# Decoder layer with 64 experts: slot product, samples' spread and slot indices moved within an expert pair

**Trace summary.** How to read it: one execution, slowest core, us unless ns; L and a number is a source line. 1 busy time by engine, 2 the same in 40 slices (tenths; PEclk the granted TensorE clock), 3 DMA queues, 4 the chain that set the end, 5 groups by cost and what they waited for, 6 DMA issues and landing times.

```text
span 980.9 us, 15000 instructions
## 1 busy us (share of the span) xinstructions
PE 952.3 (97%) x5200; PEld 533.7 (54%) x5201; DVE 563.2 (57%) x1404; ACT 203.6 (21%) x418; POOL 102.6 (10%) x76
## 2 busy tenths in 40 slices
PE   6999999999999999999989999999999999999997
PEld 2488867544547778888753443443444344344343
DVE  2613322468754010123746788788878778878764
ACT  3311231335435100002511111111111111111111
POOL 0100010100000000000112122122112212211100
PEclk9999999999999999999999999999999999999999
DMA  8995469756655384535689999999999999999993
GB/s 311 419 415 216 180 220 308 217 155 165 164 150 250 148 338 190 214 128 214 231 304 422 423 425 427 422 423 426 425 425 425 425 424 423 426 425 425 424 426 144
DMA packets 54608, 311.97 MB, mean 318 GB/s; under 512 B 9018, under 2 KB 28506, under 8 KB 33426
## 3 DMA queue, kind: packets, MB, share of 16 engines
q1 hardware_dynamic: 48338, 297.28, 76.4%
q0 software_dynamic: 5904, 12.79, 3.7%
q10 hardware_dynamic: 304, 1.08, 0.3%
HBM read 315.80 MB, written 3.95 MB: 326 GB/s over the span
## 4 chain that ended last, share of the span: by engine, by line
PE 72%; DMA 16%; SPq 5%; DVE 3%; issue 2%; ACT 0%; DVEq 0%; ACTq 0%
PE bank L843 43%; PE pA L843 18%; DMA ring<-in_w_e_gu 13%; PE pB L843 5%; PE pC L843 4%; SPq L486 3%; DMA ring<-in_w_ada 2%; PE pD L843 2%; SPq L530 1%; SPq L525 1%; DMA pT<-in_poolT 1%; PE pA L1408 0%; DVE xT L2464 0%; DVE hT L2337 0%; DMA ring<-in_poolT 0%
## 5 line engine op out<-in xcount | busy, mean ns | idle before, releaser
L843 PE MATMUL pA<-ring,qT 128*64 128x512 f32 x976 | 228.7, 596 | 6.1 <-DMA ring<-in_w_e_gu 5.8
L2447 DVE STREAM_TRANSPOSE qT<-xs 32x256 f32<-32x256 f32 x480 | 209.2, 436 | 7.6
L843 PE MATMUL bank<-hT,ring 128*128 128x264 f32 (+1 forms) x832 | 189.8, 388 | 2.3 <-ACTq L1717 2.3
L843 PEld LDWEIGHTS bank<-hT,ring 128*128 128x128 f32 (+1 forms) x832 | 154.2, 189 | 33.3 <-issue 7.4
L843 PEld LDWEIGHTS pA<-ring,qT 128*64 128x64 f32 x976 | 69.9, 137 | 137.6 <-issue 120.1
L815 POOL DMA_INDIRECT xs<-h_rows,idx x32 | 80.6, 2518 | 370.2 <-DVE idx L2427 274.4
L843 PE MATMUL bank<-wuk,ring 128*128 128x512 f32 x192 | 86.3, 597 | 0.0
L843 PE MATMUL bank<-pT 128*128 128x256 bf16 (+1 forms) x499 | 85.4, 273 | 0.2 <-issue 0.2
L843 PE MATMUL bank<-pT,vtok 128*128 128x256 bf16 (+1 forms) x264 | 71.8, 281 | 0.0
L843 PE MATMUL pB<-ring,oaT 128*64 128x512 f32 x240 | 62.0, 605 | 0.0
L843 PE MATMUL pC<-ring,oaT 128*64 128x512 f32 x240 | 60.3, 592 | 0.0
(11 more groups left out here) (356 smaller groups left out, 926.1 us busy)
## 6 DMA issues: line engine op xcount, KB each, us to landing
ring<-in_w_e_gu SPq DMA_DIRECT2D x59, 2048.0 KB, 20.8
ring<-in_w_e_dn SPq DMA_DIRECT2D x34, 1024.0 KB, 17.0
ring<-in_w_e_dn SPq DMA_DIRECT2D x13, 2048.0 KB, 19.1
ring<-in_poolT SPq DMA_DIRECT2D x64, 208.0 KB, 2.7
ring<-in_w_ada SPq DMA_DIRECT2D x12, 1024.0 KB, 11.2
ring<-in_w_bg SPq DMA_DIRECT2D x4, 3072.0 KB, 10.9
ring<-in_w_mix SPq DMA_DIRECT2D x5, 2048.0 KB, 14.9
ring<-in_w_ada SPq DMA_DIRECT2D x4, 2048.0 KB, 14.5
```

The source lines that it names most:

```text
L843: return nc.tensor.matmul(out, lhsT, rhs, start=start, stop=stop)
L2447: last = V.transpose(xTs[32 * j:32 * j + 32, q % 2, :, 32 * a:32 * a + 32], src[32 * a:32 * a + 32, j])
```

**Timings so far.**

- time, median of 3: 981.63 us (981.01 to 982.12)
- profiled execution, its own time: 982.78 us
- span of the profile: 980.9 us
- TensorE busy: 952.3 us (97%)
- VectorE busy: 563.2 us (57%)
- DMA, mean: 318 GB/s over the span
- DMA from 560 to 920 us: 424 to 426 GB/s

**Reference program.**

```
gates = sigmoid_topk_gates(hb, w_router, b_router)       # 64 experts, top 8
a = einsum('td,edf->tef', hb, w_e_gate)                  # D_EXPERT = 256, f32 weights
b = einsum('td,edf->tef', hb, w_e_up)
routed = einsum('tef,efd->td', silu(a) * b * gates[..., None], w_e_down)
shared = (silu(hb @ w_sh_gate) * (hb @ w_sh_up)) @ w_sh_down
x = x + g_f * (routed + shared)
```

**Change tried.**

`pick` and `posT` become 128 rows high, with rows 64 to 127 zeroed once, so that the slot product contracts over 128 rows. On TensorE the product for pair p+2 moves from ahead of the up products to behind them, just ahead of the spread (except in pair 0). The samples' spread moves behind the second half of the prompt's spread (except in the last pair), and its third part, which went into column groups 0 and 1 at 512 columns, now goes into all four groups at 256 columns each. On VectorE `index` and `pick_experts` move from the head of the pair to behind the product that makes the activation (except in pair 0), so behind `rests`, `gate_column` and the first six transposes.

```diff
-        posT = ksq[0:E, 0, 0:NT // 2].bitcast(BF16)
-        pick = ksq[0:E, 0, NT // 2:NT // 2 + P].bitcast(BF16).rearrange("p (a c) -> p a c", a=2)
+        posT = ksq[:, 0, 0:NT // 2].bitcast(BF16)
+        pick = ksq[:, 0, NT // 2:NT // 2 + P].bitcast(BF16).rearrange("p (a c) -> p a c", a=2)
...
             def spread_samples(q, i):
-                pe.wait_ge(s["low"], turn(i, 2 * q + 2, 2))
-                for x, part_y in enumerate(parts_y):
+                for x in range(2):
                     for hf in range(2):
-                        g = 32 * ((2 * x + hf) % 4)
-                        last = mm(pD[g:g + 32, :], gm[q % 4][:, NP_:GW], part_y[:, hf * 512:(hf + 1) * 512], False,
-                                  q == NPAIR - 2 and x > 0)
+                        g = 32 * (2 * x + hf)
+                        mm(pD[g:g + 32, :], gm[q % 4][:, NP_:GW], parts_y[x][:, hf * 512:(hf + 1) * 512], False, False)
+                for x in range(2):
+                    for hf in range(2):
+                        g, c = 32 * (2 * x + hf), hf * 512 + x * 256
+                        last = mm(pD[g:g + 32, x * 256:(x + 1) * 256], gm[q % 4][:, NP_:GW], parts_y[2][:, c:c + 256], False,
+                                  q == NPAIR - 2)
...
             def pair(p, i=None):                      # TensorE
-                if p + 2 < NPAIR:
-                    slots(p + 2, i)
+                if p == 0:
+                    slots(2, i)
                 up(p, i)
                 if p == 0:
                     shared_down(range(4, 8))
                     tokens_tr(1)
+                if p and p + 2 < NPAIR:
+                    slots(p + 2, i)
                 if p:
+                    pe.wait_ge(s["low"], turn(i, 2 * p, 2))
+                if p == NPAIR - 1:
                     spread_samples(p - 1, i)
+                if p:
                     spread(p - 1, i, range(4))
                 act_tr(p, i)
                 if p:
                     spread(p - 1, i, range(4, 8))
+                if p and p < NPAIR - 1:
+                    spread_samples(p - 1, i)
                 if p == NPAIR - 1:
                     samples_tr()
                 down(p, i)
...
             V.memset(posm, 0.0)
+            V.memset(ksq[E:P, 0, 0:NT // 2 + P], 0.0)
...
             def pair(p, i=None):                      # VectorE
-                if p + 2 < NPAIR:
-                    index(p + 2, i)
-                if p + 3 < NPAIR:
-                    pick_experts(p + 3, i)
+                if p == 0:
+                    index(2, i)
+                    pick_experts(3, i)
                 if p:
                     rests(p - 1, i)
...
                 V.scalar_tensor_tensor(out=act_s, in0=silu_s, scalar=gcol[:, p % 2:p % 2 + 1], in1=pA[:, FE:2 * FE],
                                        op0=ALU.mult, op1=ALU.mult).then_inc(s["act_s"], 1)
+                if p and p + 2 < NPAIR:
+                    index(p + 2, i)
+                if p and p + 3 < NPAIR:
+                    pick_experts(p + 3, i)
```

More of the change, by code:

```diff
@@ L2310, in pick_experts @@
                 for x in range(2):
-                    last = V.tensor_scalar(pick[:, q % 2, CAP * x:CAP * (x + 1)], ones[0:E, 0:CAP],
+                    last = V.tensor_scalar(pick[0:E, q % 2, CAP * x:CAP * (x + 1)], ones[0:E, 0:CAP],
                                            ident[0:E, bass.ds(e + x, 1)], None, ALU.mult)
@@ L2400, in _ @@
             t = fulls(n)
-            link(V.tensor_copy(posT, t[0:E, 0:NT]))
+            link(V.tensor_copy(posT[0:E], t[0:E, 0:NT]))
             dve.sem_inc(free[n % 4], 1)
```

**Estimate beforehand.** It took the weight stream (424 to 426 GB/s) and TensorE (14.3 us a turn) as close limits before, then a gather loop costing 1.2 to 1.3 us a pair, about +35 us: 1016 us, 80% range 979 to 1062.

**After the run.** Change in run time: +3.0%.

The kernel after takes 1010.75 us (median of 4, 1009.91 to 1012.7) against 981.57 us before: a ratio of 1.0296, 95% interval 1.0283 to 1.0309. It is 29.2 us slower. The profiled execution has a span of 1010.8 us.

What follows compares the result with a forecast made beforehand.

Steps and rivals of the forecast that it cites:

- TensorE's saving: Expert pairs, slot product and samples' spread: 0.3 us a pair, under 10 us in all, mostly hidden behind the weight stream.
- about 4 us to spare: Gather before the change: lands near 749.3, ahead of the next gate column at about 753.5.
- The loop's fixed part: Activation, indices, gather, activation: all of the 17.7 us loop except the gather's landing, median 12.0 us.
- How much the landing would shorten: Gather's landing in longer turns: from a median 12.0 us to about 10 us, as the weight stream pauses.
- the pauses that the prediction had in mind: Weight stream: once turns exceed its need, the ring fills, it pauses and the gather has the queues more to itself.
- The sum: Over 28 pairs: 1.2 to 1.3 us a pair on average, about +35 us, giving 1016 us.
- the shortened loop of 15.7 us: Activation to activation through the gather, with a landing of about 10 us, against a TensorE turn of 14.3 us.
- unshortened loop of 17.7 us: The same loop with the landing unchanged: TensorE waits some 3 us a pair, 85 to 90 us over 28 pairs.

**Why the prediction was right.**

**The cause of the 29 us.** The move of the slot indices on VectorE makes the kernel slower, because it closes a loop through the indirect gather. The gather takes 9.7 us to land (median) and its issue waits for the indices. Once these stand behind the activation, they also stand behind the gate column and the six transposes that wait for the gather before. One turn of indices, gather, gate column, transposes, activation, indices takes 15.5 us on average, where the weight stream and TensorE need 14.5. 28 turns give 29 us. With VectorE's move alone in the old kernel the time was 1010.39 us, that of the full change; with the full change but the gather reading indices that were ready a pair earlier it was 980.75 us, against 981.92 of before.

**That TensorE's saving is small and hidden: right, and the size was too large.** The prediction put it at 0.3 us a pair. With TensorE's new operands and samples' spread alone a turn without waits fell from 14.3 to 14.2 us, and that kernel took 981.38 us, no different from before; with the slot product's new place too it is 14.1 us, 0.2 us less than before. The weights already came at 424 GB/s, and what TensorE saved it spent waiting for them. Padding the slot product to 128 rows brought nothing where it stood (0.22 us both times); its new place, beside products of the same 128-row, 128-column shape, brought 0.1 us.

The Trainium skill, page TensorEngine Tiling (Array Packing), section "Tiling Modes", says that a change of the tiling mode drains TensorE. The trace agrees in direction: the product costs 0.22 us between products of 64 columns and 0.13 us ahead of the spread, and no run here separates a drain from the rest.

**That the gather had about 4 us to spare before: right.** The prediction had it land at 749.3 for a gate column at 753.5, 4.2 us; the median over the pairs is 4.3 us. With the indices behind the split of the results into parts, 2.2 us later, the kernel took 982.15 us, ratio 1.0003 (0.9991 to 1.0015). The test is milder than it looks, as the landing shortened by 1.6 us there; 3.4 us of slack were left. The change delays the indices by 7.9 us, before any waiting for the gather.

**The loop's fixed part: right.** The prediction had the loop from activation to activation at 17.7 us, which held 12.0 for the landing and 5.7 for all else. The trace after shows 15.6 us with 9.7 to 9.8 for the landing, so 5.8 for all else. With the indices just ahead of the activation, behind gate column and six transposes, the loop was 5.4 + 10.3 us, and the kernel took 1009.35 us: the activation need not be in it.

**How much the landing would shorten: the size was right (10 us forecast, 9.7 to 9.8 measured), the reason only in part, so the size is partly luck.** The prediction said that the weight stream would pause in the longer turns and leave the queues to the gather. The stream moved 408 GB/s after, 4% less, and most of the fall of the median landing came from GpSimd. Before, each gather was issued while VectorE subtracted the parts of the results, and held GpSimd for 2.72 us; after, it is issued beside the transposes and holds it for 0.99 us. Taking GpSimd's time off the median landing leaves 9.3 us before, 9.4 with the indices moved only behind the subtractions (425 GB/s), 8.7 after (408 GB/s), and 3.4 with the indices behind all transposes (323 GB/s). So of the 2.3 us that the median fell, 1.7 go with GpSimd's shorter time and 0.6 can be the stream's.

The median hides the pauses that the prediction had in mind. The landings of 4.0 and 4.8 us in the kernel after came while the DMA moved 160 and 210 GB/s. Eight of its 29 landings from pair 3 on took under 8 us, where none of before did, and behind six of them stand the only turns of at most 14.2 us. Four of the eight had the DMA at 396 GB/s or more, so the pause is not the reason of all; theirs is open. Were all 28 turns like the other 22, 15.9 us, the loss would be 28 x 1.4, about 40 us: the short landings gave back some 10 us. That is an estimate from these turns. By the same kind of estimate, without GpSimd's 1.7 us a turn would be 17.2 us and the loss 28 x 2.7 = 76 us; this is rather too high, as it leaves out that longer turns would pause the stream more.

**The sum.** The prediction set the shortened loop of 15.7 us against a turn of 14.3 us, 1.4 us, took 1.2 to 1.3 us a pair of it, and came to +35 us, 1016 us; measured were 1.04 us a turn, +29.2 us, 1010.75 us, inside the wide range of 979 to 1062. Two terms were off, and both made the loss smaller than forecast: the turn of before is 14.50 us on average with its waits for weights, not 14.3, and the short landings pulled the average turn down to 15.54 us. The 0.1 to 0.2 us that the prediction took off the 1.4 us had no worked reason, and its unshortened loop of 17.7 us is 3.4 us over 14.3, not some 3.

**What to carry to other kernels.**

An instruction's place in an engine's order decides what it waits for, not only when it runs. Before moving the producer of a DMA's indices, add up issue, landing, and everything that stands between the landing and the next indices in the same engine's order: if the sum exceeds a turn, the DMA's latency is paid in each turn, however idle its queue. The slack is the distance from landing to first use: here 4.3 us in the median. Indices made 2.2 us later cost nothing; made 5.4 us later, measured in turns where nothing waited for the gather, they already cost 28 us.

**What the hardware showed that I had not expected.**

- The same indirect gather held GpSimd for 2.72 us beside VectorE's f32 subtractions and 0.99 us beside its transposes, and the landing moved with it (12.0 to 10.4 us at an unchanged stream). The Trainium skill, page SBUF — State Buffer, section "Who interferes with whom", says that a `tensor_tensor` with both inputs in SBUF contends with GpSimd's reads, and infers that the writing of descriptors is spared. The trace agrees with the first half for a gather that reads its indices from SBUF; that this contention is what held GpSimd is argued from the coincidence, not shown. It isn't a fixed price: in the kernel whose gathers don't wait for new indices they were also issued beside the subtractions, and took 1.39 us, and the last gather of the kernel before took 1.19 us beside them. What decides it is open.
- TensorE's clock fell behind some of its waits. In the kernel after, TensorE waited 2.08 us for the activation up to 748.89 us, and from 748 to 752 us the granted clock was 0.66, a mixture of the two levels, 1.2 and 2.4 GHz; matmuls of 256 columns in that stretch took 0.42 us instead of 0.27. From 756 us it was 1.00 again. The same followed a wait of 1.97 us up to 902.05 us (0.61 from 902 to 906 us). The length of the wait doesn't settle it: one of 2.29 us up to 934.30 us left the clock at 1.00. The windows view of the kernel after:

```profile
744.00:748.00 4.00, 2.81 (x19) 1.34 (x15) 2.68 (x8) 0.38 (x1) 0.00 (x0) 1.00 1.01 430
748.00:752.00 4.00, 3.11 (x18) 1.93 (x22) 3.84 (x12) 0.38 (x1) 0.99 (x1) 0.66 1.01 430
```
